# Hybrid encoder layer: weight sums formed once and kept in DRAM, one product copied to its own tile, splits reordered

## The chip, the cores and the metric
The kernel runs on one core of a Trainium2 chip. The time is the device time of one execution in microseconds (us); lower is better. The engines are PE (TensorE, matrix products), DVE (VectorE), ACT (ScalarE), POOL (GpSimd) and SP (SyncE, which here only starts DMAs).

## What is computed
One layer for 2048 prompt tokens and 128 sample tokens (17 tiles of 128) with a width of 1024: attention and a pooling mixer, an output projection with LayerNorm, then a feed-forward part with a causal convolution of three taps along the tokens. The change lies in the last part:

```
up = x1 @ w_up                              # (1024) -> 2 * 2816
c = ext[0:T] * w_dw[0] + ext[1:T+1] * w_dw[1] + ext[2:T+2] * w_dw[2] + b_dw   # ext = [history, up]
a, b = split(c, 2)
ffn = (silu(a) * b) @ w_down                # 2816 -> 1024
x2 = LayerNorm(alpha * x1 + ffn + ple)
```

## The kernel before
**Precision.** Each fp32 operand is split into a high part (a copy rounded to fp32r, made by ScalarE) and a low part (the raw value minus the high part, made by VectorE or GpSimd). A product is three matmuls (lines 84 to 86): high with high, low with high, high with low.

**Blocks and periods.** `ffn` walks over three blocks of tokens, of 6, 6 and 5 tiles (blocks 0, 1, 2). In each block it walks over 22 slices `f` of 128 hidden features. One slice is a period. Even periods also hold the down projection (`downs`) of the pair of slices before, so the unit that repeats is a pair of periods. A period's up projection of two halves (`a` and `b`) is done as a Strassen scheme of seven products, named A11, A12, S2, S1, S3, S4, A22 in TensorE's order; each has 4 x 3 matmuls over half the block's columns (384 in blocks 0 and 1, 320 in block 2). In an even period the down projection stands between S3 and S4.

**Weights.** SP loads four pieces of raw weights per slice: A11, A12, S1 and A22, 256 KB each, into `w_raw`. GpSimd forms S3 = A11 - S1, S1 = S1 + A22, S2 = S1 - A11 and S4 = A12 - S2 (`combine`, lines 2671 to 2682), and does so again in each block. ScalarE makes the seven high parts (`weights`, line 2775), VectorE the seven low parts (line 2949).

**Down weights.** Per pair four pieces, d0 to d3, pass one after the other through the single buffer `d_raw`: SP loads one (line 2561), ScalarE makes its high part (`down_highs`, line 2784), GpSimd its low part (`down_lows`, line 2688), and only then SP loads the next. TensorE's `downs` waits for d3's low part.

**From the products to the hidden values.** ScalarE copies products out of PSUM (`copy` 0 to 3, line 2800) into `up_a` and `up_b`; VectorE adds the others (`join` 0 to 3, line 2967). Copy 0 takes A11 and is what S2 waits for, copy 1 takes S2 and is what S3 waits for, copy 2 takes S3 and is what A22 waits for, copy 3 takes A22. After join 3 (which needs S4), ScalarE starts the convolution (`begin`, line 2835), VectorE adds two taps for each half (`convolve`, line 2979), ScalarE applies Silu (line 2852), VectorE multiplies (`gate`, line 2990), ScalarE makes the high part of the result (line 2860), VectorE the low part. Copy 0 of slice f + 1 writes into `up_a`, which the convolution of slice f still reads, so it waits for it:

```
act.wait_ge(conv, per_f(pb, pf, 4, 1 if s == 0 else 3))
act.wait_ge(prod, per_f(b, f, PRODUCTS, j))
```

**Order.** Nothing is scheduled by a planner: each engine runs its own queue in the order in which `period`, `even_loads` and `odd_loads` are written, and waits on semaphores. In ScalarE's `period` the rest of the slice before (`finish_up`: begin, copy 3, begin) comes first, then the carry into `up_a`, the high part of A22, Silu, in odd periods the high part of d1, copy 0, and then the rest. The high part of d3 and then that of S4 end an odd period.

**Other places.** Between blocks the sums and LayerNorm of the block before are finished, and its tiles are stored and reloaded. The phase before (`mix`) prepares slice 0 of block 0 ahead.

## Time and profile before
| | us |
|---|---|
| median of 3 executions | 3293.91 (3289.79 to 3296.38) |
| the profiled execution | 3302.04 |
| its span, first to last instruction | 3300.3 |
| PE busy | 2918.2 (88%) |
| VectorE busy | 2228.4 (68%) |
| ScalarE busy | 1478.7 (45%) |
| GpSimd busy | 1417.7 (43%) |
| mean granted TensorE clock | 0.937 |

The feed-forward part begins at 1442 us of the span and fills the rest. Its steady parts are about 1548 to 2024 (block 0), 2172 to 2649 (block 1) and 2788 to 3217 (block 2); between them lie the turns from one block to the next. Busy shares are means over stages: which wait ends last has to be read in each stage.

### The profile page before, as it was taken

How to read it: one execution, taken by the hardware profiler on the slowest of the kernel's cores; microseconds unless marked ns; L12 is line 12 of the kernel's file. 1: busy time of each engine (PE TensorE's matmuls, PEld its weight loads, DVE VectorE, ACT ScalarE, POOL GpSimd, SP SyncE). 2: the span in 40 equal slices, each digit the busy share in tenths (PEclk: the TensorE clock that was granted, in tenths of full speed). 3: DMA queues.
4: the chain of work that ended last, by engine and by line, in shares of the span. 5: the costliest groups of instructions: out<-in, count | busy, mean ns of one | idle time of the engine just before them, and what ended most of it. 6: DMA issues, size and time to landing. Idle time of an engine off the chain costs nothing. (4 is left out here: it accounts for less than half of the span.)

```text
span 3300.3 us, 47350 instructions
## 1 busy us (share of the span) xinstructions
PE 2918.2 (88%) x14597; PEld 2540.4 (77%) x14597; DVE 2228.4 (68%) x3062; ACT 1478.7 (45%) x2981; POOL 1417.7 (43%) x1023
## 2 busy tenths in 40 slices
PE   8998999999998999978989997689989867878776
PEld 6887777777776888867888887678888866777775
DVE  5544767787764444456676777867777787677776
ACT  4333557777772222233343444334434344444442
POOL 5432645676664443353233334533333363233332
PEclk9997989999999999988999999899999988889898
DMA  3226541222134322343121213212112123121111
GB/s 132 90 70 135 171 133 36 46 51 50 43 122 137 106 95 99 109 146 106 54 67 47 73 55 124 91 69 73 54 60 64 51 98 131 54 70 62 55 64 47
DMA packets 203178, 275.58 MB, mean 84 GB/s; under 512 B 63376, under 2 KB 106096, under 8 KB 201680
## 3 DMA queue, kind: packets, MB, share of 16 engines
q1 hardware_dynamic: 203056, 274.08, 27.1%
q8 instruction: 61, 1.00, 0.1%
q14 instruction: 61, 0.50, 0.0%
HBM read 211.45 MB, written 62.56 MB: 83 GB/s over the span
## 5 line engine op out<-in xcount | busy, mean ns | idle before, releaser
L2949 DVE TENSOR_TENSOR mx_w_lo<-ff_w_raw,mx_w_hi 128x512 fp32r<-128x512 f32 x390 | 323.4, 840 | 98.2 <-ACT mx_w_hi L2775 94.3
L84 PE MATMUL ff_u<-mx_odd,mx_w_hi 128*128 128x384 f32 (+1 forms) x264 | 118.2, 448 | 234.0 <-ACT ff_up_a L2800 234.0
L3003 DVE TENSOR_TENSOR ho_raw<-ho_raw,ff_d 128x512 f32<-128x512 f32 x264 | 169.3, 684 | 183.9 <-PE ff_d L86 162.7
L2775 ACT ACTIVATE mx_w_hi<-ff_w_raw 128x512 fp32r<-128x512 f32 x390 | 242.9, 623 | 85.3 <-PE ff_uy L86 44.5
L2688 POOL TENSOR_TENSOR mx_odd<-ff_d_raw,mx_odd 128x512 fp32r<-128x512 f32 x66 | 107.0, 1621 | 395.6 <-ACT mx_odd L2784 395.6
L84 PEld LDWEIGHTS ff_u<-mx_odd,mx_w_hi 128*128 128x128 f32 x264 | 67.2, 254 | 253.4 <-ACT ff_up_a L2800 188.8
L1566 POOL TENSOR_TENSOR at_p_lo<-at_p,at_p_hi 128x512 fp32r<-128x512 f32 (+2 forms) x160 | 188.1, 1176 | 162.6 <-ACT at_p_hi L1603 160.8
L2671 POOL TENSOR_TENSOR ff_w_raw<-ff_w_raw 128x512 f32<-128x512 f32 x65 | 98.7, 1519 | 369.5 <-DMA ff_w_raw<-in_w_ffn_p 368.2
L2784 ACT ACTIVATE mx_odd<-ff_d_raw 128x512 fp32r<-128x512 f32 x66 | 41.1, 623 | 450.7 <-PE ff_d L86 440.0
L1596 ACT ACTIVATE at_p<-at_s 128x512 f32<-128x512 f32 (+1 forms) x320 | 170.2, 532 | 108.7 <-PE at_s L1792 55.2
L1708 DVE TENSOR_TENSOR at_p_lo<-at_p,at_p_hi 128x512 fp32r<-128x512 f32 (+1 forms) x160 | 188.6, 1179 | 43.1 <-ACT at_p_hi L1603 42.1
L2979 DVE SCALAR_TENSOR_TENSOR ff_cv_a<-ff_up_a,ff_taps,ff_cv_a 128x768 f32<-128x768 f32 (+1 forms) x132 | 197.5, 1496 | 27.3 <-ACT ff_cv_a L2835 11.2
L1603 ACT ACTIVATE at_p_hi<-at_p 128x512 fp32r<-128x512 f32 (+1 forms) x320 | 179.0, 560 | 0.0
L84 PE MATMUL ff_d<-mx_odd,ff_h_hi 128*128 128x512 f32 x364 | 144.8, 398 | 38.1 <-issue 20.9
L2979 DVE SCALAR_TENSOR_TENSOR ff_cv_b<-ff_up_b,ff_taps,ff_cv_b 128x768 f32<-128x768 f32 (+1 forms) x132 | 166.2, 1259 | 7.8 <-DVE ff_cv_b L2979 2.4
L1679 DVE TENSOR_REDUCE at_neg_max<-mx_m 128x1 f32<-128x512 f32 (+2 forms) x214 | 128.3, 604 | 46.9 <-PE mx_m L1755 26.0
L86 PE MATMUL ff_d<-mx_odd,ff_h_hi 128*128 128x512 f32 x364 | 143.9, 395 | 0.0
L85 PE MATMUL ff_d<-mx_odd,ff_h_lo 128*128 128x512 f32 x364 | 143.9, 395 | 0.0
L1810 PE MATMUL at_o<-at_p_hi,at_v_one 128*66 128x512 f32 (+1 forms) x320 | 119.4, 373 | 3.4 <-DVE at_p_lo L1708 2.2
L2682 POOL TENSOR_TENSOR ff_w_raw<-ff_w_raw 128x512 f32<-128x512 f32 x65 | 99.5, 1531 | 46.5 <-DVE mx_w_lo L2949 41.7
L3003 DVE TENSOR_TENSOR ff_y<-ff_y,ff_d 128x512 f32<-128x512 f32 x110 | 70.6, 684 | 71.7 <-PE ff_d L86 71.7
L1812 PE MATMUL at_o<-at_p_hi,at_v_lo 128*64 128x512 f32 (+1 forms) x320 | 115.4, 361 | 0.0
(550 smaller groups left out, 10224.8 us busy)
## 6 DMA issues: line engine op xcount, KB each, us to landing
ff_w_raw<-in_w_ffn_p SPq DMA_DIRECT2D x260, 256.0 KB, 3.0
ff_d_raw<-in_w_ffn_p SPq DMA_DIRECT2D x132, 256.0 KB, 2.6
ho_raw<-in_x SPq DMA_DIRECT2D x17, 512.0 KB, 4.1
mx_m_raw<-scratch_mix_t SPq DMA_DIRECT2D x17, 512.0 KB, 5.2
scratch_x_t<-mx_work SPq DMA_DIRECT2D x17, 512.0 KB, 2.6
scratch_y<-mx_work SPq DMA_DIRECT2D x17, 512.0 KB, 2.9
ho_raw<-in_x_t SPq DMA_DIRECT2D x32, 256.0 KB, 3.3
mx_work<-in_w_mix_p SPq DMA_DIRECT2D x16, 512.0 KB, 4.2
```

The lines of the kernel that those rows point to most:

```text
L84: pe.matmul(out, lh, rh, start=first, stop=False, **kw)
L85: pe.matmul(out, ll, rh, start=False, stop=False, **kw)
L86: return pe.matmul(out, lh, rl, start=False, stop=last, **kw)
L1566: pool.tensor_tensor(p_lo[:, e % H_RING, 0:b - a], p[:, e % P_RING, 0:b - a], f32(p_hi[:, e % H_RING, 0:b - a]), ALU.subtract).then_inc(lo ...
L1596: act.activation(p[:, i % P_RING, 0:b - a], ps_s[i % S_BANKS][:, 0:b - a], ACT.Exp).then_inc(expd, 1)
L1603: act.activation(p_hi[:, i % H_RING, 0:b - a], p[:, i % P_RING, 0:b - a], ACT.Copy).then_inc(hid, 1)
L1679: dve.tensor_reduce(neg_max[:, tile % 4, c:c + 1], ps_m[n % M_BANKS][:, 0:peak_width(n)], AX.X, ALU.max, negate=True).then_inc(reduced, 1)
L1708: dve.tensor_tensor(p_lo[:, e % H_RING, 0:b - a], p[:, e % P_RING, 0:b - a], f32(p_hi[:, e % H_RING, 0:b - a]), ALU.subtract).then_inc(lo_ ...
L2775: act.activation(w[j][0], raw, ACT.Copy).then_inc(whi, 1)
L2949: dve.tensor_tensor(w[j][1], raw, f32(w[j][0]), ALU.subtract).then_inc(wlo_dve, 1)
L2979: op = dve.scalar_tensor_tensor(out[:, 0:pw], up[s][:, k:k + pw], tap, out[:, 0:pw], ALU.mult, ALU.add)
L3003: dve.tensor_tensor(y[t][:, H[i]], y[t][:, H[i]], ps_d[2 * (t % 2) + i][:, :], ALU.add)\
```

## The change
The sums S3, S1, S2 and S4 are formed in block 0 only. They are stored in a DRAM tensor `kept_sums` (four stores of 256 KB per slice, slice 0 by `mix`), and blocks 1 and 2 load them from there (four loads of sums in place of the load of raw S1, with A11, A12 and A22 as before). In blocks 1 and 2 the low parts of S3 and S4 are made by GpSimd and no longer by VectorE. A11's product is copied into a tile of its own, `first`, and join 0 adds from it. ScalarE's order changes: the high part of S4 moves into `finish_up` behind copy 3, copy 0 stands ahead of d1's high part, and d3's high part moves from the end of the odd period to behind copy 0 of the even period that follows. In block 0 VectorE makes S4's low part after the gate. GpSimd's order is written anew (`even`, `odd`). SP's queue interleaves stores and loads. In the diff `even` and `combine` are GpSimd's, the `k == 0` case is ScalarE's `copy`, the last line VectorE's `period`. The wait for the constants and T1's high part move behind the first products of block 0.

```
-POOL_W = ()
-DVE_W = tuple(j for j in range(PRODUCTS) if j not in POOL_W)
+SUMS = (S3, S1, S2, S4)
+POOL_W = ((), (S3, S4), (S3, S4))
+DVE_W = tuple(tuple(j for j in range(PRODUCTS) if j not in POOL_W[b]) for b in range(3))
...
+            def store_sums(f, roles):
...
+                for j in roles:
+                    sp.wait_ge(combined, sum_n(0, f, SUMS.index(j)))
...
+                    sp.dma_start(kept(f, j), w_raw[:, j, :]).then_inc(sums_out[j], 16)
...
             def even_loads(b, f, p, at_next, at_d):
...
-                nb, nf = following(b, f, 2)
-                load_down(b, p, at_d, 0)
-                if nb < 3:
-                    load_up(nb, nf, p + 1 if nb == b else 0, 0, at_next, (A11, A22, A12, S1))
-                load_down(b, p, at_d, 1)
+                if b == 0:
+                    store_sums(f + 1, (S3, S1, S2))
+                next_loads(b, f, p, 0, at_next, (A11, A22))
+                load_down(b, p, at_d, 0)
+                if b == 0:
+                    store_sums(f + 1, (S4,))
+                next_loads(b, f, p, 0, at_next, (S2, A12, S1, S3))
+                load_down(b, p, at_d, 1)
+                next_loads(b, f, p, 0, at_next, (S4,))
...
+            def even(b, f, p):
...
+                if b == 0:
+                    if not (isinstance(f, int) and f == 0):
+                        combine(0, f + 1, p, 1, (0, 1, 2))
+                        down_lows(0, p - 1, (3,))
+                        combine(0, f + 1, p, 1, (3,))
+                    if not (isinstance(f, int) and f == FT - 2):
+                        combine(0, f + 2, p + 1, 0, (0, 1, 2))
+                    down_lows(0, p, (0,))
+                    if not (isinstance(f, int) and f == FT - 2):
+                        combine(0, f + 2, p + 1, 0, (3,))
+                else:
+                    if not (isinstance(f, int) and f == 0):
+                        down_lows(b, p - 1, (3,))
+                    weight_low(b, f + 1, S3)
+                    if not at_end(b, p):
+                        down_lows(b, p, (0,))
+                    weight_low(b, f + 1, S4)
...
+                if k == 0:
+                    act.wait_ge(joined, per_f(pb, pf, 4, 0))
+                else:
+                    act.wait_ge(conv, per_f(pb, pf, 4, 1 if s == 0 else 3))
...
                 carry_out(b, f, p, i, 0)
                 copy(b, f, par, 3)
+                if nb < 3:
+                    weights(nb, nf, (S4,))
                 begin(b, f, p, i, 1)
...
                     activate(*before[:4])
+                copy(b, f, i, 0)
                 if i == 1:
                     down_highs(b, p, (0, 1) if at_end(b, p) else (1,))
-                copy(b, f, i, 0)
+                elif before is not None:
+                    down_highs(before[0], before[2], (3,))
...
-                    weights(b, f, (A22,), par)
+                    weights(b, f, (S4, A22), par)
```

The first place is ScalarE at the step from an odd to an even period (slices 1 and 2 of block 1). `ff_d_raw` is d3 here, `ff_w_raw` a weight; L2775 and L2857 are high parts of weights, L2835 and L2923 `begin`, L2852 and L2943 Silu, L2800 and L2888 copies, L2885 copy 0. Before:

```order
L2775 ACTIVATE mx_w_hi<-ff_w_raw 128x512 [waits ff_prod,ff_combined]
L2784 ACTIVATE ho_hi<-ff_d_raw 128x512 [waits ff_down,ff_d_in]
L2775 ACTIVATE mx_w_hi<-ff_w_raw 128x512 [waits ff_prod,ff_combined]
L2835 ACTIVATE ff_cv_a<-ff_up_a,ff_taps 128x768 [waits ff_hlo,ff_joined]
L2819 ACTIVATE ff_carry<-ff_up_a 128x2
L2800 ACTIVATE ff_up_b<-ff_u 128x6x64 [waits ff_prod,ff_conv]
L2835 ACTIVATE ff_cv_b<-ff_up_b,ff_taps 128x768 [waits ff_mul,ff_copied,ff_joined]
L2819 ACTIVATE ff_carry<-ff_up_b 128x2
L2809 ACTIVATE ff_up_a<-ff_carry 128x2 [waits ff_carried,ff_conv]
L2775 ACTIVATE ho_hi<-ff_w_raw 128x512 [waits ff_prod,ff_raw_in22_0]
L2852 ACTIVATE ff_cv_a<-ff_cv_a 128x768 [waits ff_conv]
L2800 ACTIVATE ff_up_a<-ff_u 128x6x64 [waits ff_prod,ff_conv]
```

Now:

```order
L2857 ACTIVATE mx_w_hi<-ff_w_raw 128x512 [waits ff_prod,ff_sums_in4]
L2923 ACTIVATE ff_cv_a<-ff_up_a,ff_taps 128x768 [waits ff_hlo,ff_joined]
L2907 ACTIVATE ff_carry<-ff_up_a 128x2
L2888 ACTIVATE ff_up_b<-ff_u 128x6x64 [waits ff_prod,ff_conv]
L2857 ACTIVATE mx_w_hi<-ff_w_raw 128x512 [waits ff_prod,ff_sums_in5]
L2923 ACTIVATE ff_cv_b<-ff_up_b,ff_taps 128x768 [waits ff_mul,ff_copied,ff_joined]
L2907 ACTIVATE ff_carry<-ff_up_b 128x2
L2897 ACTIVATE ff_up_a<-ff_carry 128x2 [waits ff_carried,ff_conv]
L2857 ACTIVATE ho_hi<-ff_w_raw 128x512 [waits ff_prod,ff_raw_in22_0]
L2943 ACTIVATE ff_cv_a<-ff_cv_a 128x768 [waits ff_conv]
L2885 ACTIVATE ff_first<-ff_u 128x384 [waits ff_prod,ff_joined]
L2866 ACTIVATE ho_hi<-ff_d_raw 128x512 [waits ff_down,ff_d_in]
```

d3's high part stood ahead of the first `begin` and now stands behind copy 0; S4's high part (the row that waits for `ff_sums_in5`) stood ahead of the first `begin` too and now stands between copy 3 and the second `begin`. Copy 0 itself still stands behind Silu and behind the carry into `up_a`.

The second place is GpSimd in the last pair of block 1. L2671 to L2682 are the four sums, L2688 is a down piece's low part. Before:

```order
L2671 TENSOR_TENSOR ff_w_raw<-ff_w_raw 128x512 [waits ff_raw_in3,ff_wlo_dve,ff_raw_in0,ff_combined]
L2674 TENSOR_TENSOR ff_w_raw<-ff_w_raw 128x512 [waits ff_raw_in22_1,ff_combined]
L2676 TENSOR_TENSOR ff_w_raw<-ff_w_raw 128x512 [waits ff_combined]
L2682 TENSOR_TENSOR ff_w_raw<-ff_w_raw 128x512 [waits ff_wlo_dve,ff_raw_in1,ff_combined]
L2671 TENSOR_TENSOR ff_w_raw<-ff_w_raw 128x512 [waits ff_raw_in3,ff_wlo_dve,ff_raw_in0,ff_combined]
L2674 TENSOR_TENSOR ff_w_raw<-ff_w_raw 128x512 [waits ff_raw_in22_0,ff_combined]
L2676 TENSOR_TENSOR ff_w_raw<-ff_w_raw 128x512 [waits ff_combined]
L2688 TENSOR_TENSOR mx_odd<-ff_d_raw,mx_odd 128x512 [waits ff_dhi]
L2682 TENSOR_TENSOR ff_w_raw<-ff_w_raw 128x512 [waits ff_wlo_dve,ff_raw_in1,ff_combined]
L2688 TENSOR_TENSOR mx_odd<-ff_d_raw,mx_odd 128x512 [waits ff_dhi]
L2688 TENSOR_TENSOR ff_d_own<-ff_d_raw,ff_d_own 128x512 [waits ff_dhi]
L2688 TENSOR_TENSOR ho_lo<-ff_d_raw,ho_hi 128x512 [waits ff_dhi]
```

Now, where L2752 is a down piece's low part and L2716 the low part of S3 or S4:

```order
L2752 TENSOR_TENSOR ho_lo<-ff_d_raw,ho_hi 128x512 [waits ff_dhi]
L2716 TENSOR_TENSOR mx_w_lo<-ff_w_raw,mx_w_hi 128x512 [waits ff_whi]
L2752 TENSOR_TENSOR mx_odd<-ff_d_raw,mx_odd 128x512 [waits ff_dhi]
L2716 TENSOR_TENSOR mx_w_lo<-ff_w_raw,mx_w_hi 128x512 [waits ff_whi]
L2752 TENSOR_TENSOR mx_odd<-ff_d_raw,mx_odd 128x512 [waits ff_dhi]
L2752 TENSOR_TENSOR ff_d_own<-ff_d_raw,ff_d_own 128x512 [waits ff_dhi]
L2716 TENSOR_TENSOR mx_w_lo<-ff_w_raw,mx_w_hi 128x512 [waits ff_whi] x2
```

The eight sums of a pair are gone, four low parts have come. In block 0 the sums stay, and the pair's first three no longer wait behind d3's low part; the last pair of block 0 begins like this now (L2733 to L2746 are the sums):

```order
L2733 TENSOR_TENSOR ff_w_raw<-ff_w_raw 128x512 [waits ff_wlo_dve,ff_raw_in3,ff_sums_out4,ff_raw_in0,ff_combined]
L2736 TENSOR_TENSOR ff_w_raw<-ff_w_raw 128x512 [waits ff_raw_in22_1,ff_combined]
L2740 TENSOR_TENSOR ff_w_raw<-ff_w_raw 128x512 [waits ff_sums_out2,ff_wlo_dve,ff_combined]
L2752 TENSOR_TENSOR ho_lo<-ff_d_raw,ho_hi 128x512 [waits ff_dhi]
L2746 TENSOR_TENSOR ff_w_raw<-ff_w_raw 128x512 [waits ff_wlo_dve,ff_sums_out5,ff_raw_in1,ff_combined]
L2752 TENSOR_TENSOR mx_odd<-ff_d_raw,mx_odd 128x512 [waits ff_dhi] x2
L2752 TENSOR_TENSOR ff_d_own<-ff_d_raw,ff_d_own 128x512 [waits ff_dhi]
```

Ahead of each sum there is a new wait, for the store of the sum before it in the same buffer (`ff_sums_out`).

## Rows read from the trace of the kernel before
**Rows 1.** Waits of TensorE: start, block 0, turn 0 to 1, block 1, block 2.
```profile
PE ff_u L84 <- ACT ff_up_a L2800: 23.1, 3, 10.3
...
PE ff_u L84 <- ACT ff_up_a L2800: 42.8, 19, 3.7
...
PE ff_u L84 <- ACT ff_up_a L2800: 17.2, 3, 9.3
...
PE ff_u L84 <- ACT ff_up_a L2800: 44.2, 19, 4.5
...
PE ff_u L84 <- ACT ff_up_a L2800: 77.4, 17, 8.0
```

**Rows 2.** Timeline of TensorE: four S2 products, idle time before each in brackets.
```profile
1918.14 0.44 PE L84 MATMUL ff_u<-mx_odd,mx_w_hi 128*128 128x384 f32 x1 [1.11 <-ACT ff_up_a L2800]
...
1936.55 0.69 PE L84 MATMUL ff_u<-mx_odd,mx_w_hi 128*128 128x384 f32 x1 [3.55 <-ACT ff_up_a L2800]
...
2940.88 0.42 PE L84 MATMUL ff_u<-mx_odd,mx_w_hi 128*128 128x320 f32 x1 [2.12 <-ACT ff_up_a L2800]
...
2961.39 0.64 PE L84 MATMUL ff_u<-mx_odd,mx_w_hi 128*128 128x320 f32 x1 [7.92 <-ACT ff_up_a L2800]
```

**Rows 3.** Windows after two of them: length, TensorE busy (count), granted clock.
```profile
2961.40:2966.40 5.00, 5.00 (x19) 0.50 0.25 72
...
1937.00:1942.00 5.00, 5.00 (x17) 0.50 0.02 5
```

**Rows 4.** Timeline, block 2, even period: VectorE, GpSimd, ScalarE.
```profile
2949.04 0.54 DVE L2967 TENSOR_TENSOR ff_up_a<-ff_up_a,ff_uz 128x256 f32<-128x256 f32 x2
...
2953.14 1.75 DVE L2979 SCALAR_TENSOR_TENSOR ff_cv_a<-ff_up_a,ff_taps,ff_cv_a 128x512 f32<-128x512 f32 x1
...
2959.09 0.74 DVE L2979 SCALAR_TENSOR_TENSOR ff_cv_b<-ff_up_b,ff_taps,ff_cv_b 128x512 f32<-128x512 f32 x1
...
2961.29 0.82 DVE L2990 TENSOR_TENSOR ff_cv_a<-ff_cv_a,ff_cv_b 128x640 f32<-128x640 f32 x1
...
2951.38 1.29 POOL L2688 TENSOR_TENSOR ho_lo<-ff_d_raw,ho_hi 128x512 fp32r<-128x512 f32 x1 [3.88 <-ACT ho_hi L2784]
2952.63 1.71 POOL L2671 TENSOR_TENSOR ff_w_raw<-ff_w_raw 128x512 f32<-128x512 f32 x1
...
2950.67 0.63 ACT L2784 ACTIVATE ho_hi<-ff_d_raw 128x512 fp32r<-128x512 f32 x1 [3.11 <-DMA ff_d_raw<-in_w_ffn_p]
...
2951.73 0.80 ACT L2835 ACTIVATE ff_cv_a<-ff_up_a,ff_taps 128x512 f32<-128x512 f32 x1
```

**Rows 5.** Timeline, block 2, odd period: VectorE, ScalarE.
```profile
2984.72 0.55 DVE L2967 TENSOR_TENSOR ff_up_a<-ff_up_a,ff_uz 128x256 f32<-128x256 f32 x2 [0.47 <-PE ff_uz L86]
...
2985.53 0.82 ACT L2835 ACTIVATE ff_cv_a<-ff_up_a,ff_taps 128x512 f32<-128x512 f32 x1 [0.17 <-issue]
...
2991.04 0.61 ACT L2784 ACTIVATE mx_odd<-ff_d_raw 128x512 fp32r<-128x512 f32 x1
```

**Rows 6.** Timeline, products of 384 columns: VectorE, GpSimd, ScalarE.
```profile
1912.76 2.77 DVE L2979 SCALAR_TENSOR_TENSOR ff_cv_a<-ff_up_a,ff_taps,ff_cv_a 128x768 f32<-128x768 f32 x2 [0.57 <-ACT ff_cv_a L2835]
...
1916.61 1.02 DVE L2979 SCALAR_TENSOR_TENSOR ff_cv_b<-ff_up_b,ff_taps,ff_cv_b 128x768 f32<-128x768 f32 x1 [0.15 <-DVE ff_cv_b L2979]
1917.66 0.96 DVE L2990 TENSOR_TENSOR ff_cv_a<-ff_cv_a,ff_cv_b 128x768 f32<-128x768 f32 x1
...
1926.79 0.56 DVE L2967 TENSOR_TENSOR ff_up_a<-ff_up_a,ff_uz 128x384 f32<-128x384 f32 x1 [0.31 <-PE ff_uz L86]
...
1930.39 4.00 DVE L2979 SCALAR_TENSOR_TENSOR ff_cv_a<-ff_up_a,ff_taps,ff_cv_a 128x768 f32<-128x768 f32 x2
...
1917.79 1.99 POOL L2688 TENSOR_TENSOR mx_odd<-ff_d_raw,mx_odd 128x512 fp32r<-128x512 f32 x1 [4.23 <-ACT mx_odd L2784]
...
1928.98 1.02 ACT L2835 ACTIVATE ff_cv_a<-ff_up_a,ff_taps 128x768 f32<-128x768 f32 x1
```

**Rows 7.** DMA issues of the page: size, median us to landing.
```profile
ff_d_raw<-in_w_ffn_p SPq DMA_DIRECT2D x132, 256.0 KB, 2.6
```

194 lines of the change are left out of this document (121 added, 73 removed).

## Prediction
> **What bounds the kernel now.** I first split TensorE's waits by stage, since nothing of the change touches the span before the feed-forward part, apart from four stores. In all stages of it one wait stands out: S2 waits for ScalarE's copy 0 [rows 1]. It cost 42.8 us in the steady part of block 0 and 44.2 us in block 1, 19 times each, so 9.5 pairs of periods each; 77.4 us in 17 waits in block 2; 23.1 at the start and 17.2 in one turn. The timeline of TensorE shows the pattern [rows 2]: with 384 columns an odd period waits 1.11 us and an even one 3.55, with 320 columns 2.12 and 7.92. So a pair waits 4.7 us in blocks 0 and 1 and 10.0 us in block 2.
>
> The stalls cost a second time. After the long ones the granted clock stood at 0.50, that is at 1.2 instead of 2.4 GHz: 17 matmuls in 5 us and 19 in 5 us [rows 3]. Half of at least 5 us is lost there, 2.5 us a pair. The first matmul after a stall shows which stalls did this: 0.69 and 0.64 us after 3.55 and 7.92 us of idling, but 0.44 and 0.42 after 1.11 and 2.12 [rows 2]. In blocks 0 and 1 not every long stall ends at the low clock for so long, so I count 2 us there and 2.3 in block 2.
>
> Why is copy 0 late? Block 2, even period [rows 4]: join 3 starts at 2949.04, but `begin` only at 2951.73, because d3's high part waited for its DMA until 2950.67. The first convolution then took from 2953.14 to 2959.09, 5.95 us, while the second, of the same four instructions and the gap between taps, took 2.2 (2959.09 to 2961.29). The difference is GpSimd, which formed its sums from 2952.63 on: the two engines take turns. The same shows with 384 columns [rows 6]: two taps take 4.00 us under sums and 2.77 beside one of them, where one tap alone takes 1.02; and d1's low part, ready at 1917.79 while the gate ran, lasted 1.99.
>
> In the words of the Trainium skill, SBUF — State Buffer, Who interferes with whom: a VectorE instruction with two SBUF inputs contends with a GpSimd instruction that reads SBUF, and the loser stands still for the whole instruction. The rows above agree (5.95 against 2.2 us).
>
> **What the separate tile does.** Copy 0 no longer waits for the convolution, but it still stands behind the carry into `up_a` and Silu, which wait for it. So `first` alone gives nothing; the order around it does.
>
> **Block 2, a pair.** Even period: 7.92 us of stall. In the undisturbed case `begin` follows join 3 by 0.81 us (2984.72 to 2985.53 [rows 5]), here by 2.69; d3's and S4's high parts are gone from there: 1.9 us less. Without sums the convolution falls from 5.95 to 2.2: 3.75 less. That leaves 2.3. Odd period: 2.12 us; copy 0 ahead of d1's high part gives 0.6 (0.61 [rows 5]), and the one sum that slowed the convolution about 0.4, an estimate (with 384 columns 2.77 stood against 2 x 1.02). That leaves 1.1. Together 3.4 us in place of 10.0, and no slow clock, if nothing new is in the way: 12.3 - 3.4 = 8.9 us gained.
>
> Something is. S4's high part now ends while the first convolution runs, and GpSimd makes the low part at once: 1.3 us of the port (1.29 [rows 4], the low part of a piece of the same size). If it slips in between the two taps, where VectorE waits for its own semaphore, the convolution ends 1.2 us later, in both periods. Besides, d1's low part comes later (copy 0 stands ahead of it, the gate too), so that d2, loaded only after it (2.6 us to landing, [rows 7]), copy 2 and VectorE's joins follow some 0.4 us later in the odd period. Then the pair waits 1.1 + 1.2 and 2.3 + 1.2 + 0.4, 6.2 us, the longer stall is 3.9 and still drops the clock, some 1.8 us. 12.3 - 8.0 = 4.3 us gained. Bounds 4.3 and 8.9; I take 5.5, nearer the low one, since S4's high part falls on the gap by the rows. Times 9.5 pairs (8.5 of the rows and the last): 52 us.
>
> **Block 1, a pair.** Odd: copy 0 loses d1's 0.6 and the sum's 0.7 (2.77 against 2 x 1.02), so the stall of 1.11 goes. Even: join 3 at 1926.79, `begin` at 1928.98 [rows 6]; 0.7 after the join would do, 1.5 less; the taps 4.00 against 2.1, 1.9 less; 0.15 us stays of 3.55. But GpSimd's two low parts (S4's, then a down piece's) now fall between the second convolution's taps and ahead of the gate. The gate began at 1917.66; after two turns of 1.3 us, less what the earlier convolution gains, it begins about 1.9 later; copy 1 stands behind it in ScalarE's queue, while S2 itself ends 1.1 earlier. Copy 1 had time to spare before, about as much as one turn of the port and half of another; S3 then waits about 1.2 us in each period, an estimate. Sum: 4.7 + 2.0 removed, 2.4 + 0.15 added, 4.2 gained, 6.6 if the port is free. 9.5 x 4.2 = 40 us.
>
> **Block 0, a pair.** The sums stay. GpSimd can't form S4's sum until VectorE has made S4's low part of the slice before, now behind the gate, and d1's low part queues behind that sum: two turns of the port, about 2.6 us, later than 1917.79. d2's landing, its high part and copy 2 shift with it, and A22, which waits for copy 2, stands 1.7 us (2.6 less an estimated 0.9 of slack); join 3 is some 2.5 us late. In the even period `begin` gains 1.5, but the sums still fall on the convolution, and d3's low part now stands between them and S4: I get 3.1 us ahead of S2 and 2.6 ahead of S3. 7.4 us and a slow stretch now and then, against 4.7 + 2.0. The four stores per slice go through SP behind waits that are over by then; their 2.6 us or so hide behind the down projection, and if that cover were gone they would come on top. I count +0.7 us a pair, +7 in all, with bounds of -2 and +4 a pair (-19, +38).
>
> **The rest.** In each turn S2's waits are of the same make (17.2 us in three), DMAs of tokens and outputs bound what is left: 8 us each, 16 together. The start waits 23.1 us for copy 0, but the token splits on GpSimd and d2's late DMA follow right behind: 4 us. The stores at the end of `mix` stand ahead of a wait on the last output anyway: 0.
>
> **Sum.** -52 - 40 + 7 - 16 - 4 = -105 us. The trace's own execution took 3302.0 us (span 3300.3), so a profiled one would take 3197; it lies 8 us above the median of 3293.9, from which I predict 3189 us.
>
> **Rivals.**
> The port stays free: GpSimd's low parts start while a tap runs and wait for its end, or fall into joins, which read PSUM and show no slowing. For it: the second case is as near as 0.1 us. Then block 2 gives 8.9 x 9.5 = 85, block 1 6.6 x 9.5 = 63, block 0 19, the turns 25, the start 4: 196 us, 3098 us. Chance 0.18.
>
> The gain is half eaten: block 0 pays its +38, and in the other blocks the low parts meet every convolution and gate (30 each), turns 12: 38 - 30 - 30 - 12 = -34 us, 3260 us. Against it: the sums, eight per pair, do weigh more than four low parts. Beside this stands the Trainium skill, Perfetto Trace Analysis, Optimizing Scalar/DVE Operations: moving work between VectorE and GpSimd "might not help", because they share a port. Taken alone it makes the move of the two low parts worthless; no run here shows it yet. Chance 0.17.
>
> Slower: the down pieces' chain. d1, d2 and d3 follow one another through one buffer and one SP queue, and that queue now also waits for sums, stores and S4's low part, with 9 or 10 transfers of 256 KB per period in place of 6. If d2 lands later by x, copy 2, join 3 and the next S2 are late by x in some 30 of the 33 pairs. It decides at 105 / 30 = 3.5 us over the 2.6 of now; at 4.5 us the kernel takes 3189 + 135 = 3324. Against it: the DMA engines are mostly idle. Chance 0.08. Between it and the half-eaten case lies no measurable change: 0.03.
>
> **Numbers.** The forecast has 0.54. The range reaches from the free port to the half-eaten gain: 3095 to 3262, leaving out the slower end and little else. 0.2% (6.6 us) is about what a measurement can tell here. Faster 0.89, within 0.2% 0.03, slower 0.08.
>
> **What the profile after would show.** S2's waits for copy 0 in block 2 of 2.3 and 3.9 us (1.1 and 2.3 if the port is free); in block 1 almost none, but waits of S3 for copy 1 of about 1.2; in block 0 waits of A22 for copy 2. `begin` 0.8 us after join 3 in even periods. The first convolution of block 2 at 3.4 us, or at 2.2. The granted clock of blocks 1 and 2 nearer 1. Wrong it would be if S2 waited for anything else than copy 0, such as a load of a sum, or if d2 landed late enough to hold copy 2 in blocks 1 and 2.

## The result and the profile after
The changed kernel takes 3185.7 us (median of 4 executions, 3183.7 to 3193.2) against 3294.0 of before: ratio 0.9677, 95% interval 0.9658 to 0.9695. Its profiled execution took 3193.2 us, with a span of 3191.4. The page, its first part:

```profile
span 3191.4 us, 47547 instructions
## 1 busy us (share of the span) xinstructions
PE 2892.4 (91%) x14597; PEld 2504.5 (78%) x14597; DVE 2122.7 (67%) x2974; ACT 1457.8 (46%) x2959; POOL 1271.7 (40%) x935
```

VectorE lost 106 us of work, GpSimd 146, TensorE waits less. Where the time went I read by stage, from TensorE's first matmul of S2 in an even period to the same one eight pairs later, in both traces:

| stage | before, us | after, us | difference | forecast for it |
|---|---|---|---|---|
| ahead of the feed-forward part | 1442.5 | 1444.2 | +1.7 | 0 |
| start, to the first steady pair | 124.1 | 115.9 | -8.2 | |
| block 0, 8 pairs | 423.4 | 429.5 | +6.0 | +5.6 |
| turn 0 to 1 | 201.7 | 194.0 | -7.6 | |
| block 1, 8 pairs | 423.3 | 386.5 | -36.8 | -33.6 |
| turn 1 to 2 | 193.6 | 180.1 | -13.6 | |
| block 2, 8 pairs | 408.6 | 362.4 | -46.2 | -44 |
| the end | 83.0 | 78.9 | -4.1 | |

The four stages without a forecast of their own were to give -33 together (start -4, turns -16, and the pairs that the eights leave out); they gave -33.5. (The product begins at 1566.66, 1990.06, 2191.71, 2615.04, 2808.68 and 3217.30 us before, at 1560.07, 1989.52, 2183.55, 2570.06, 2750.11 and 3112.49 after.) The waits of TensorE, by total, times and longest, in blocks 0, 1 and 2 (from 1500 to 2000, 2155 to 2600 and 2725 to 3120 us):

```profile
PE ff_u L84 <- ACT ff_up_b L2888: 23.5, 10, 11.7
PE ff_d L84 <- DVE ff_h_lo L3092: 17.8, 9, 2.5
PE ff_u L84 <- ACT ff_first L2885: 15.6, 9, 1.8
...
PE ff_u L84 <- ACT ff_first L2885: 19.4, 16, 1.3
...
PE ff_u L84 <- ACT ff_first L2885: 41.4, 18, 3.1
```

They answer to [rows 1]: S2 still waits for copy 0 in blocks 1 and 2, but 19.4 and 41.4 us in place of 44.2 and 77.4. Block 0 has two new waits, of A22 for copy 2 and of the down projection for the low part of the hidden values. The 11.7 us of A22 belong to the start, at 1500; in the steady part it waits 1.2 to 1.5 us. The timeline of TensorE shows one of each kind, the idle time in brackets, as [rows 2] did:

```profile
1820.99 0.44 PE L84 MATMUL ff_u<-ff_x_own,ho_hi 128*128 128x384 f32 x1 [1.30 <-ACT ff_up_b L2888]
...
1829.32 0.45 PE L84 MATMUL ff_u<-mx_odd,mx_w_hi 128*128 128x384 f32 x1 [1.79 <-ACT ff_first L2885]
...
1838.67 0.49 PE L84 MATMUL ff_d<-mx_odd,ff_h_hi 128*128 128x512 f32 x1 [1.27 <-DVE ff_h_lo L3092]
...
2361.43 0.44 PE L84 MATMUL ff_u<-mx_odd,mx_w_hi 128*128 128x384 f32 x1 [1.17 <-ACT ff_first L2885]
...
2377.51 0.44 PE L84 MATMUL ff_u<-mx_odd,mx_w_hi 128*128 128x384 f32 x1 [1.25 <-ACT ff_first L2885]
...
2961.32 0.42 PE L84 MATMUL ff_u<-mx_odd,mx_w_hi 128*128 128x320 f32 x1 [2.13 <-ACT ff_first L2885]
...
2976.58 0.64 PE L84 MATMUL ff_u<-mx_odd,mx_w_hi 128*128 128x320 f32 x1 [2.68 <-ACT ff_first L2885]
```

With 320 columns an odd period waits 2.13 us now and an even one 2.68, or 2.27 in other pairs. What the clock did behind the last two of these rows (length, TensorE busy, granted clock), behind two more waits of S2 in block 2 (2.13 us before 2825.20, 2.27 us before 2841.59), and in block 1 as a whole:

```profile
2961.30:2966.30 5.00, 4.98 (x34) 1.00 0.24 76
2976.60:2981.60 5.00, 5.00 (x24) 0.66 0.10 32
...
2825.20:2830.20 5.00, 5.00 (x23) 0.66 0.25 82
2841.59:2846.59 5.00, 5.00 (x34) 1.00 0.11 34
...
2190.00:2578.00 388.00, 369.75 (x1927) 1.00 0.31 98
```

In block 1 the low clock is gone. In block 2 the clock stayed at 1.00 (2.4 GHz) behind one wait of 2.13 us, and behind another of the same length its mean over the next 5 us was 0.66, so for most of them it stood at 1.2 GHz. Behind 2.27 us both occur too; behind all waits of 2.68 us and more in this block it was 0.66. The length of the wait just before does not settle it.

Why copy 0 still comes late in block 2, even period (VectorE, GpSimd, ScalarE):

```profile
2923.93 0.54 DVE L3064 TENSOR_TENSOR ff_up_a<-ff_up_a,ff_uz 128x256 f32<-128x256 f32 x2
2926.17 0.75 DVE L3076 SCALAR_TENSOR_TENSOR ff_cv_a<-ff_up_a,ff_taps,ff_cv_a 128x512 f32<-128x512 f32 x1 [1.70 <-ACT ff_cv_a L2925]
...
2927.32 1.69 DVE L3076 SCALAR_TENSOR_TENSOR ff_cv_a<-ff_up_a,ff_taps,ff_cv_a 128x512 f32<-128x512 f32 x1
...
2929.20 0.74 DVE L3076 SCALAR_TENSOR_TENSOR ff_cv_b<-ff_up_b,ff_taps,ff_cv_b 128x512 f32<-128x512 f32 x1
...
2927.17 1.30 POOL L2716 TENSOR_TENSOR mx_w_lo<-ff_w_raw,mx_w_hi 128x512 fp32r<-128x512 f32 x1 [2.47 <-ACT mx_w_hi L2857]
...
2924.80 0.82 ACT L2923 ACTIVATE ff_cv_a<-ff_up_a,ff_taps 128x512 f32<-128x512 f32 x1 [1.74 <-DVE ff_up_a L3064]
...
2930.96 0.42 ACT L2885 ACTIVATE ff_first<-ff_u 128x320 f32<-128x320 f32 x1
```

This is [rows 4] now: `begin` follows join 3 by 0.87 us in place of 2.69, and the first convolution takes from 2926.17 to 2929.20, 3.0 us in place of 5.95. Its second tap takes 1.69 where the first takes 0.75: S4's low part on GpSimd began 0.15 us ahead of it. Copy 0 stands behind. In block 1 the same turn of the port falls on the same place (3.11 us for two taps, 2.17 undisturbed), and the gate is free:

```profile
2372.22 3.11 DVE L3076 SCALAR_TENSOR_TENSOR ff_cv_a<-ff_up_a,ff_taps,ff_cv_a 128x768 f32<-128x768 f32 x2 [1.61 <-ACT ff_cv_a L2923]
2375.25 2.17 DVE L3076 SCALAR_TENSOR_TENSOR ff_cv_b<-ff_up_b,ff_taps,ff_cv_b 128x768 f32<-128x768 f32 x2
2377.46 0.96 DVE L3087 TENSOR_TENSOR ff_cv_a<-ff_cv_a,ff_cv_b 128x768 f32<-128x768 f32 x1
...
2373.22 1.29 POOL L2716 TENSOR_TENSOR mx_w_lo<-ff_w_raw,mx_w_hi 128x512 fp32r<-128x512 f32 x1 [2.87 <-ACT mx_w_hi L2857]
```

In block 0 the sums start when their loads have landed, before the second convolution is through. They stretch its last tap, the gate (0.96 undisturbed) and the low parts behind it, and the low part of the hidden values comes last:

```profile
1827.08 2.95 DVE L3076 SCALAR_TENSOR_TENSOR ff_cv_b<-ff_up_b,ff_taps,ff_cv_b 128x768 f32<-128x768 f32 x2
1830.07 1.92 DVE L3087 TENSOR_TENSOR ff_cv_a<-ff_cv_a,ff_cv_b 128x768 f32<-128x768 f32 x1
1831.91 1.77 DVE L3043 TENSOR_TENSOR mx_w_lo<-ff_w_raw,mx_w_hi 128x512 fp32r<-128x512 f32 x1
...
1837.46 0.95 DVE L3092 TENSOR_TENSOR ff_h_lo<-ff_cv_a,ff_h_hi 128x768 fp32r<-128x768 f32 x1
...
1827.95 1.27 POOL L2733 TENSOR_TENSOR ff_w_raw<-ff_w_raw 128x512 f32<-128x512 f32 x1 [6.56 <-DMA ff_w_raw<-in_w_ffn_p]
1829.39 1.78 POOL L2736 TENSOR_TENSOR ff_w_raw<-ff_w_raw 128x512 f32<-128x512 f32 x1 [0.17 <-POOL ff_w_raw L2733]
```

### The profile page after: what moved, and what is told of

It is laid out like the page before. It is cut to its first block and busy times, and to the rows that moved or that the text cites. A ratio compares the mean times of both kernels' runs of the same rounds, so it can differ in the third digit from the quotient of the medians.

```text
span 3191.4 us, 47547 instructions
## 1 busy us (share of the span) xinstructions
PE 2892.4 (91%) x14597; PEld 2504.5 (78%) x14597; DVE 2122.7 (67%) x2974; ACT 1457.8 (46%) x2959; POOL 1271.7 (40%) x935
## 5 line engine op out<-in xcount | busy, mean ns | idle before, releaser
L3043 DVE TENSOR_TENSOR mx_w_lo<-ff_w_raw,mx_w_hi 128x512 fp32r<-128x512 f32 x302 | 269.5, 908 | 35.9 <-ACT mx_w_hi L2857 35.6
L2752 POOL TENSOR_TENSOR mx_odd<-ff_d_raw,mx_odd 128x512 fp32r<-128x512 f32 x66 | 96.3, 1458 | 447.0 <-ACT mx_odd L2866 447.0
L2857 ACT ACTIVATE mx_w_hi<-ff_w_raw 128x512 fp32r<-128x512 f32 x390 | 241.5, 622 | 27.0 <-PE ff_uy L86 25.0
L3076 DVE SCALAR_TENSOR_TENSOR ff_cv_a<-ff_up_a,ff_taps,ff_cv_a 128x768 f32<-128x768 f32 (+1 forms) x132 | 165.7, 1255 | 100.8 <-ACT ff_cv_a L2923 60.3
L2716 POOL TENSOR_TENSOR mx_w_lo<-ff_w_raw,mx_w_hi 128x512 fp32r<-128x512 f32 x88 | 124.2, 1411 | 261.4 <-ACT mx_w_hi L2857 260.7
L84 PE MATMUL ff_d<-mx_odd,ff_h_hi 128*128 128x512 f32 x364 | 148.7, 409 | 57.0 <-DVE ho_raw L3100 19.7
L84 PE MATMUL ff_u<-mx_odd,mx_w_hi 128*128 128x384 f32 (+1 forms) x264 | 100.2, 380 | 100.3 <-ACT ff_first L2885 100.3
L84 PEld LDWEIGHTS ff_u<-mx_odd,mx_w_hi 128*128 128x128 f32 x264 | 55.5, 210 | 117.8 <-ACT ff_first L2885 97.8
L86 PE MATMUL ff_d<-mx_odd,ff_h_hi 128*128 128x512 f32 x364 | 146.5, 402 | 0.0
L3076 DVE SCALAR_TENSOR_TENSOR ff_cv_b<-ff_up_b,ff_taps,ff_cv_b 128x768 f32<-128x768 f32 (+1 forms) x132 | 138.8, 1052 | 10.1 <-DVE ff_cv_b L3076 2.4
L84 PEld LDWEIGHTS ff_d<-mx_odd,ff_h_hi 128*128 128x128 f32 x364 | 70.8, 194 | 77.3 <-issue 40.9
L2923 ACT ACTIVATE ff_cv_a<-ff_up_a,ff_taps 128x768 f32<-128x768 f32 (+1 forms) x66 | 63.3, 959 | 137.7 <-DVE ff_up_a L3064 135.9
```

The lines of the kernel that those rows point to most:

```text
L84: pe.matmul(out, lh, rh, start=first, stop=False, **kw)
L86: return pe.matmul(out, lh, rl, start=False, stop=last, **kw)
L2857: act.activation(w[j][0], raw, ACT.Copy).then_inc(whi, 1)
L3043: dve.tensor_tensor(w[j][1], raw, f32(w[j][0]), ALU.subtract).then_inc(wlo_dve, 1)
L3076: op = dve.scalar_tensor_tensor(out[:, 0:pw], up[s][:, k:k + pw], tap, out[:, 0:pw], ALU.mult, ALU.add)
```

## The experiments
Each time is a ratio to the kernel before on the same chip; the changed kernel's is 0.9677. The table gives for all of them the lengths of a pair, from the starts of one product over several pairs, in us. The code cuts are shortened: `...` stands for lines left out, cases at the first and last slices of a block are left out too, and the remarks behind `#` are no part of the code.

| kernel | ratio (95% interval) | block 0 | block 1 | block 2 |
|---|---|---|---|---|
| before | 1 | 53.0 | 52.9 | 51.1 |
| changed | 0.9677 (0.9658 to 0.9695) | 53.7 | 48.5 | 45.4 |
| before_order | 0.9870 (0.9853 to 0.9887) | 51.3 | 51.3 | 49.1 |
| old_order | 0.9870 (0.9855 to 0.9886) | 56.0 | 50.7 | 47.8 |
| copy0_in_up_a | 0.9651 (0.9638 to 0.9665) | 53.2 | 48.5 | 45.5 |
| lows_vector | 0.9648 (0.9633 to 0.9662) | 53.2 | 48.7 | 45.7 |
| s4_behind | 0.9688 (0.9673 to 0.9703) | 53.0 | 48.6 | 45.5 |
| behind_d2_first | 0.9676 (0.9660 to 0.9692) | 53.5 | 48.1 | 45.9 |
| d3_low_first | 0.9612 (0.9596 to 0.9628) | 51.4 | 48.5 | 45.3 |
| hidden_low_early | 0.9602 (0.9586 to 0.9618) | 51.5 | 48.5 | 45.5 |
| copy0_ahead | 0.9538 (0.9505 to 0.9571) | 53.2 | 46.5 | 42.9 |
| copy0_block0 | 0.9553 (0.9537 to 0.9569) | 52.9 | 46.3 | 42.9 |
| copies_ahead | 0.9502 (0.9479 to 0.9526) | 52.2 | 45.6 | 42.9 |
| copies_ahead_plain | 0.9503 (0.9487 to 0.9519) | 52.2 | 45.6 | 43.0 |

Pairs of the same code differ by up to 0.7 us between runs in block 0, since a wait of 1.25 or of 2.5 us alternates there without a fixed pattern.

### The order alone, and all but the order
**before_order**, on the kernel before:

```
-                    weights(b, f, (A22,), par)          # VectorE, behind the gate
+                    weights(b, f, (S4, A22), par)
...
                 copy(b, f, par, 3)                       # ScalarE, finish_up
+                weights(nb, nf, (S4,))
...
-                if i == 1: down_highs(b, p, (1,))        # period
-                copy(b, f, i, 0)
+                copy(b, f, i, 0)
+                if i == 1: down_highs(b, p, (1,))
+                elif before is not None: down_highs(before[0], before[2], (3,))
...
-                    down_highs(b, p, (3,) if i == 1 else (0,))   # end of period
-                    weights(nb, nf, (S4,))
+                    down_highs(b, p, (0,))
```

> Edit: the kernel before with ScalarE's new order alone: S4's high part behind copy 3, copy 0 (still into up_a) ahead of d1's high part, d3's behind copy 0 of the even period that follows, and VectorE's low part of S4 behind the gate. The sums are formed in every block, nothing is stored, GpSimd's order is that of before, so the sums of the odd slice stand behind d3's low part. Nothing is left out. Theory A (the order carries nearly all of it, since it takes d3's DMA away from begin and, by way of d3's low part, the sums away from the first convolution): the first convolution of block 2 falls from 5.95 to about 2.2 us in even periods, S2 waits 1.5 to 2.5 us there in place of 7.9: 0.967 to 0.975 of before. Theory B (the stored sums are needed for it: the sums meet the convolution in this order too): begin gains 1.9 us in block 2 and 1.5 in block 1 in even periods, the convolution stays at 5 to 6 us: about 32 us, 0.990. Theory C (the sums, later than before, hold up S2's high part and by it copy 2, join 3 and the next begin): 1.0 or more.

Block 2, even period, VectorE and GpSimd:

```profile
2919.46 0.75 DVE L2983 SCALAR_TENSOR_TENSOR ff_cv_a<-ff_up_a,ff_taps,ff_cv_a 128x512 f32<-128x512 f32 x1 [1.70 <-ACT ff_cv_a L2837]
...
2921.62 0.75 DVE L2983 SCALAR_TENSOR_TENSOR ff_cv_b<-ff_up_b,ff_taps,ff_cv_b 128x512 f32<-128x512 f32 x1
...
2924.57 1.78 DVE L2953 TENSOR_TENSOR mx_w_lo<-ff_w_raw,mx_w_hi 128x512 fp32r<-128x512 f32 x1
...
2924.39 1.41 POOL L2688 TENSOR_TENSOR ho_lo<-ff_d_raw,ho_hi 128x512 fp32r<-128x512 f32 x1 [8.70 <-ACT ho_hi L2784]
2925.76 1.72 POOL L2671 TENSOR_TENSOR ff_w_raw<-ff_w_raw 128x512 f32<-128x512 f32 x1
```

No theory as it stood: the convolution did fall to 2.2 us (2919.46 to 2921.62), with the sums formed as before, since they queue behind d3's low part, which now comes behind copy 0. But all four then lie on VectorE's low parts, A22 waits 2.4 us for copy 2 and the down projection up to 2.4 for the low part of the hidden values, and half of what the convolution wins is lost. Theory A's mechanism holds, its size does not.

**old_order**, the changed kernel with ScalarE's order of before:

```
-                    weights(nb, nf, (S4,))               # finish_up
...
-                copy(b, f, i, 0)                         # period
                 if i == 1: down_highs(b, p, (1,))
-                elif before is not None: down_highs(before[0], before[2], (3,))
+                copy(b, f, i, 0)
...
-                if i == 0: down_highs(b, p, (0,))
+                down_highs(b, p, (3,) if i == 1 else (0,))
+                weights(nb, nf, (S4,))
```

> Edit: ScalarE's order is that of before: d1's high part ahead of copy 0, d3's and then S4's high part at the end of an odd period, ahead of the first begin; the stored sums, the tile first and GpSimd's low parts stay. Nothing is left out. Theory A (the order carries a large part): in even periods begin waits again for d3's DMA, 1.5 to 2.4 us, and S4's and d3's low parts both fall on the first convolution; in odd periods S4's low part is made before the convolution, which wins 0.9, and d1's high part costs 0.6. S2 waits 5 to 6 us in even and 1.8 in odd periods of block 2, plus 3 us a pair there, plus 2 in block 1, plus 1 in block 0: about 57 us, 3243 us, 0.985 of before. Theory B (all the gain comes from the sums that GpSimd no longer forms): 3180 to 3195 us, 0.967.

Theory A: 0.987, with waits of S2 of 4.96 and 1.72 us in block 2. The two parts give 1.3% each alone and 3.2% together. The 1.3% of old_order is a sum of two signs: its pair is 3.0 us longer than before in block 0, and 2.2 and 3.3 us shorter in blocks 1 and 2. I read the rest so: the order keeps d3's DMA off `begin` and the sums off the convolution, and only stored sums keep them off what stands behind it as well.

### The tile and the offload
**copy0_in_up_a**:

```
-                if k == 0:
-                    act.wait_ge(joined, per_f(pb, pf, 4, 0))
-                else:
-                    act.wait_ge(conv, per_f(pb, pf, 4, 1 if s == 0 else 3))
+                act.wait_ge(conv, per_f(pb, pf, 4, 1 if s == 0 else 3))
...
-                    act.activation(first[:, 0:HALVES[b]], ps_x[par][:, 0:HALVES[b]], ACT.Copy).then_inc(copied, 1)
...
-                    op = dve.tensor_tensor(dst, held if k == 0 else dst, src, ALU.add)
+                    op = dve.tensor_tensor(dst, dst, src, ALU.add)
```

> Edit: A11's product is copied straight into up_a again, behind the wait for the convolution, and join 0 adds in place; the order of ScalarE, the stored sums and GpSimd's low parts stay. Nothing is left out. Theory A (the tile of its own gives nothing where copy 0 stands behind the carry into up_a and Silu, which wait for the same convolution): S2's waits are the same within 0.1 us, 3184 to 3192 us, 0.967 to 0.969 of before. Theory B (the tile carries part of the gain): S2 waits 1 to 2 us longer in each of the 66 periods, 3250 us or more.

Theory A: no loss that can be measured, S2's waits are 2.19 and 2.33 us where they were 2.13 and 2.27.

**lows_vector**:

```
-POOL_W = ((), (S3, S4), (S3, S4))
+POOL_W = ((), (), ())
```

> Edit: the low parts of S3 and S4 go back from GpSimd to VectorE in blocks 1 and 2, S4's behind the gate as in block 0. Nothing is left out. Theory A (the offload costs, since S4's low part stands between two taps): the taps of the first convolution fall to 0.75 us each in block 2, S2 waits about 1.0 us less in every period and the clock stays up, minus 3.9 us a pair in block 2 and minus 1.9 in block 1, while VectorE's two low parts of 0.68 us hide behind TensorE's products: 3131 us, 0.951 of before. Theory B (the offload pays, part of the measured gain comes from it): VectorE's joins and the low part of the hidden values come 0.7 to 1.4 us later in every period, and that shows as waits for them: 3200 to 3215 us, 0.973.

**s4_behind**:

```
-                    weights(nb, nf, (S4,))               # finish_up, now for block 0 only
...
+                if b > 0:                                # period, behind copy 0 and d1 (d3)
+                    weights(b, f, (S4,))
...
-                    weight_low(b, f + 1, S4)             # GpSimd, even; odd likewise
+                    weight_low(b, f, S4)                 # behind d3's (d1's) low part
```

> Edit: in blocks 1 and 2 the high part of S4 moves from between copy 3 and the second begin to behind copy 0 and d1's (d3's) high part, and GpSimd makes S4's low part behind that of d1 (d3). Nothing is left out. Theory A (the port): in the changed kernel the second tap of the first convolution takes 1.69 us in both periods of block 2, beside one tap of 0.75, because S4's low part (1.30 us) lies exactly there. So both taps take 0.75 now, S2 waits 1.2 us in odd and 1.3 to 1.7 in even periods of block 2 (2.13 and 2.3 to 2.7 in the changed kernel), about 0.3 in block 1 (1.17 and 1.25), and the stretches at a granted clock of 0.66 behind S2 go: 3.9 us a pair in block 2, 1.9 in block 1, together 55 us: 3131 us, 0.951 of before. Theory B (not the port): the tap lasts 1.69 us for a cause of its own, and the waits stay: 3186 us, 0.967. Theory C (the port only moves): two low parts in a row behind the gate hold up VectorE's own low parts, the low part of the hidden values comes 1 to 2 us later and the down projection waits for it: 3170 to 3190 us.

In both, both taps took 0.75 us and S2 waited 1.20 us in odd periods, as Theory A has it; but neither came near its 0.951, since in both the gain was given back in the same pair. In lows_vector and s4_behind S2 in even periods waited 3.05 and 2.34 us, A22 0.7 to 1.4 and 1.6 to 2.1. The wait of the down projection that Theory C names did not come in s4_behind; lows_vector lies between its two theories. What came late is seen in block 2, odd period, of s4_behind (GpSimd, SP, ScalarE, TensorE):

```profile
2924.56 1.48 POOL L2754 TENSOR_TENSOR mx_odd<-ff_d_raw,mx_odd 128x512 fp32r<-128x512 f32 x1 [6.74 <-ACT mx_odd L2870]
2926.00 1.75 POOL L2718 TENSOR_TENSOR mx_w_lo<-ff_w_raw,mx_w_hi 128x512 fp32r<-128x512 f32 x1
...
2927.99 0.33 SPq L2596 DMA_DIRECT2D ff_w_raw<-scratch_sums  x1
2928.67 0.33 SPq L2606 DMA_DIRECT2D ff_d_raw<-in_w_ffn_p  x1
...
2931.46 0.63 ACT L2870 ACTIVATE ff_d_own<-ff_d_raw 128x512 fp32r<-128x512 f32 x1 [3.69 <-DMA ff_d_raw<-in_w_ffn_p]
...
2933.05 0.41 PE L84 MATMUL ff_u<-ff_x_own,ho_hi 128*128 128x320 f32 x1 [1.74 <-ACT ff_up_b L2892]
```

d1's low part ended at 2926.04. d2's load started at 2928.67, for SP's queue had the load of S4's sum ahead of it, which waited for S4's low part to 2927.75. d2's high part, copy 2 behind it and A22 followed. In the changed kernel S4's low part, early and in the way of a tap, cleared that queue. In lows_vector the same queue acts, less: VectorE's low part of S4 ends at 2919.94, the load of S4's sum starts at 2920.18 and d2's at 2920.85, 1.5 us behind d1's low part, and VectorE then stands idle for 1.31 us, for a high part that ScalarE makes behind d2's. To take the queue out of s4_behind:

**behind_d2_first**, s4_behind and in SP's queue:

```
-                next_loads(b, f, p, 0, at_next, (S4,))       # end of even_loads
...
                 load_down(b, p, at_d, 2)                     # odd_loads
+                next_loads(b, f - 1, p, 0, at_next, (S4,))
```

> Edit: s4_behind, and besides SP's load of S4's sum, which stood ahead of d2's load in SP's queue, stands behind it. Nothing is left out. What s4_behind showed: both taps fell to 0.75 us and S2 waited 1.20 us in odd periods as forecast, but A22 now waited 1.75 for copy 2 and S2 2.34 in even periods; d1's low part ended at 2926.04 and d2's load started only at 2928.67, 0.7 behind the load of S4's sum, which waits for S4's low part (ended at 2927.75). Theory A (S4's low part so early was what kept SP's queue clear for d2; the queue takes back what the port gives): with the load of S4 out of the way d2's load starts 0.25 us after d1's low part, copy 2 comes 2.4 us earlier, A22's wait goes and S2's in even periods falls to 1.3 to 1.7 us; 3.7 us a pair in block 2 and 1.9 in block 1: 0.951 to 0.955 of before. Theory B (join 3 is late for VectorE's own work, its two low parts of 1.79 us behind the gate): A22's wait goes, but S2's in even periods stays above 2.2: 0.960 to 0.964. Theory C (the queue plays no part): 0.969 as s4_behind.

A22's wait is gone, so the queue was what held it; but S2 in even periods waits 3.85 us (VectorE, TensorE):

```profile
2920.99 2.38 DVE L3049 TENSOR_TENSOR mx_w_lo<-ff_w_raw,mx_w_hi 128x512 fp32r<-128x512 f32 x2
...
2925.47 0.54 DVE L3070 TENSOR_TENSOR ff_up_a<-ff_up_a,ff_uz 128x256 f32<-128x256 f32 x2
...
2932.03 0.63 PE L84 MATMUL ff_u<-mx_odd,mx_w_hi 128*128 128x320 f32 x1 [3.85 <-ACT ff_first L2889]
```

Theory B in its mechanism (its time was too low, the run stayed at 0.9676): VectorE comes to join 3 at 2925.47, 2.6 us after the last matmul of S4's product (2922.60 to 2922.91), since its low parts now meet GpSimd's twice more: one takes 1.78 us in place of 0.68, two together 2.38 in place of 1.28. In none of the three places tried is the low part of S4 free for VectorE. In the changed kernel an odd period of block 2 is one chain of VectorE, from join 3 at 2908.80 to join 3 at 2923.93 (window: length, busy time and count of PE, PEld, DVE, ACT, POOL, clock):

```profile
2908.80:2923.93 15.13, 13.00 (x89) 12.74 (x88) 13.17 (x23) 10.74 (x30) 5.12 (x5) 1.00 0.32 103
```

It works for 13.17 of 15.13 us, and 1.63 of the rest is `begin`. With GpSimd's low part moved (s4_behind, behind_d2_first) or taken back (lows_vector) the same stretch takes 16.3 to 17.1 us. So the offload of the two low parts gave nothing that can be seen in the time: of S4's, 0.68 us on VectorE is replaced by about 0.9 more at a tap. Whether it would still give nothing with d2's load ahead of S4's in lows_vector, where 1.31 us of idle time are to be had, was not run. The Trainium skill, Perfetto Trace Analysis, Optimizing Scalar/DVE Operations, says that offloading between these two "might not help", since they share a port; lows_vector at 0.9648 and the changed kernel at 0.9677 agree.

### What copy 0 can do with a tile of its own
**copy0_ahead**:

```
                     finish_up(*before)
+                copy(b, f, i, 0)
                 carry_in(b, f, p, i, 0)
...
-                copy(b, f, i, 0)
```

> Edit: in the changed kernel copy 0, which writes into its own tile first, moves ahead of the carry into up_a, the high part of A22 and Silu, to right behind the second begin. Nothing is left out. Only the separate tile allows this place. Theory A: copy 0 no longer waits for the convolution and S2's waits (2.13 and about 2.5 us in block 2, 1.17 and 1.25 in block 1) go; but copy 1 still stands behind the gate and the high part of the hidden values, so S3 now waits, 1.4 us in odd and 2.0 in even periods of block 2: 1 to 3 us a pair there, 0.5 in block 1, together 15 to 35 us: 0.957 to 0.962 of before. Theory B (copy 1 eats all of it): 0.967. Theory C (nothing stands in its place): 0.942.

Better than Theory A's range: in block 2 S3 waits 1.21 us in odd periods and 1.41 in even ones (1.4 and 2.0 forecast), S2 0.62 in even ones, and the clock stays at 1.00 over the pair (2883.96 to 2926.89). 0.9538 is 1.4% below the changed kernel, some 46 us, with one line moved. The gain lies in the even period, join 3 to join 3 (length, then TensorE, its weight loads, VectorE, ScalarE, GpSimd, clock):

```profile
2889.19:2916.92 27.73, 25.71 (x139) 22.54 (x138) 19.79 (x35) 10.99 (x30) 6.09 (x5) 1.00 0.36 114
2916.92:2932.07 15.15, 13.89 (x93) 13.36 (x92) 13.19 (x24) 10.86 (x30) 5.41 (x5) 1.00 0.33 103
```

The even period took 30.02 us in the changed kernel (2923.93 to 2953.95) and takes 27.73; the odd one stays at 15.15, with VectorE at work for 13.19 of it. The tile is worth nothing at the place where the change puts copy 0, and that much three operations earlier.

### Block 0
**d3_low_first**:

```
-                        combine(0, f + 1, p, 1, (0, 1, 2))
                         down_lows(0, p - 1, (3,))
-                        combine(0, f + 1, p, 1, (3,))
+                        combine(0, f + 1, p, 1)
```

> Edit: in block 0 of the changed kernel GpSimd makes d3's low part ahead of the first three sums again, as the kernel before did, in place of between the third and the fourth. Nothing is left out. Theory A (block 0's loss is GpSimd's new order): in the changed kernel the sums start as soon as their loads have landed, 1.1 us before copy 0, and stretch the last tap and the gate (1.92 us where the gate alone takes 0.96); in before_order, where they stand behind d3's low part, the gate took 0.96 and a pair of block 0 51.4 us against 53.7, at a clock of 1.00 against 0.97. So the pair falls to 51.4 to 52.6 us: 11 to 23 us, 0.961 to 0.964 of before. Theory B (it is the stores or the loads that block 0 pays for): 0.967.

**hidden_low_early**:

```
-                    weights(b, f, (S4, A22), par)
+                    weights(b, f, (S4,))
+                    if par == 0 and b == 0: hidden_low(*before)
+                    weights(b, f, (A22,), par)
```

> Edit: in the even periods of block 0 of the changed kernel VectorE makes the low part of the hidden values right behind S4's low part, ahead of those of A22 and A11 and of join 0. Nothing is left out. Theory A: TensorE's down projection waits in block 0 for that low part (2.5 us in two pairs of three, 1.25 in the others; the first matmuls after it run at the low clock), since three low parts of 1.8 us, stretched by the sums on GpSimd, stand ahead of it. It ends about 3 us earlier now, the wait goes and the clock stays up: 2 to 3 us a pair, 20 to 30 us, 0.959 to 0.962 of before. Theory B (join 0 and join 1, late by then, hold copy 2 or A22 in their place): 0.966 to 0.969.

Theory A in both: 51.4 and 51.5 us a pair. Of the 2.3 us a pair that d3_low_first wins, TensorE's idle time gives about 1.0 (34.6 us in 8 pairs from 1569 to 1980, 42.1 in the changed kernel's) and the clock most of the rest (0.99 in place of 0.97). d3_low_first still stores the sums and still waits for them, so the stores are not what block 0 pays for; it has the pair of before_order, which stores nothing (51.3), and the same waits of A22 (1.24) and S2 (1.82).

### Together
**copy0_block0** is the three of them:

> Edit: copy0_ahead, hidden_low_early and d3_low_first together. Nothing is left out. The first gave 0.9538 of before and acts in all blocks, the second 0.9602 and acts in block 0 alone (0.0075 less than the changed kernel). Theory A (they add up): 0.9538 - 0.0075 - 0.004 = 0.942, with 0.939 to 0.947 for what d3's place gives beside the others. Theory B (in block 0 they take away the same wait, the one of the down projection): 0.950 to 0.954.

**copies_ahead** adds:

```
+                copy(b, f, i, 1)                         # ahead of product_hi and of A12's high part
                 product_hi(*before[:4])
...
-                if i == 1: down_highs(b, p, (2,))
...
                 copy(b, f, i, 2)
+                if i == 1: down_highs(b, p, (2,))
```

> Edit: copy0_block0, and besides copy 1 stands ahead of the high parts of the hidden values and of A12, and copy 2 ahead of d2's high part. Nothing is left out. In copy0_ahead what was left in block 2 were waits of S3 for copy 1 (1.21 and 1.41 us) and one of S2 for copy 0 (0.62), in a pair of 42.9 us. Theory A (ScalarE's order still bounds): those of S3 go, 2.6 us a pair in block 2, 0.7 in block 1: about 32 us less than copy0_block0, 0.932. Theory B (VectorE bounds an odd period: from one join 3 to the next it stood idle only 1.6 us of 15.1 in the changed kernel, and copy 1 has no part in that): TensorE waits as long at another place, such as S2 for copy 0 or S4 for join: 0.940 to 0.944, as copy0_block0.

**copies_ahead_plain** leaves hidden_low_early out again:

> Edit: copies_ahead without hidden_low_early, that is the changed kernel with copies 0, 1 and 2 ahead and, in block 0, d3's low part ahead of the sums. Nothing is left out. In block 0 copies_ahead took 52.2 us a pair: the down projection began early and then waited 3.05 us for VectorE's add of its second tile (the adds were queued behind joins and low parts that the sums stretch), and the clock fell to a mean of 0.96; d3_low_first, without the early low part, took 51.4 us with 4.8 us of waits (A22 1.24, S2 1.82, down projection 1.74) at a clock of 1.00. Theory A (ScalarE's order takes A22's and S2's waits away, one wait of about 1.7 us for the hidden values stays, the clock stays up): 48.4 to 50 us a pair in block 0, 23 to 39 us less than copies_ahead: 0.938 to 0.943 of before. Theory B (VectorE's work under the sums bounds block 0's even periods whatever the order): the down projection waits as much longer as the products win, 51 to 52 us: 0.947 to 0.951.

The three don't add up: 0.9553, no less than copy0_ahead alone (Theory B, just above its range). copies_ahead takes 0.5% more off, in blocks 0 and 1 alone (in block 2 as its Theory B has it; its time lies above both ranges), and the plain form is as fast (Theory B). Block 0 takes 52 to 53 us whether the low part of the hidden values is early or not: early, the down projection starts and stands still 3.05 us later for VectorE's add of its second tile; late, it waits 3.75 us ahead of its first matmul. TensorE in block 0 of copies_ahead and copies_ahead_plain, windows of one pair of block 2 and, of TensorE alone, of block 1:

The first three rows are of copies_ahead:

```profile
1828.75 0.80 PE L84 MATMUL ff_d<-mx_odd,ff_h_hi 128*128 128x512 f32 x1 [3.05 <-DVE ho_raw L3102]
...
2876.70:2919.58 42.88, 39.44 (x228) 35.90 (x228) 33.12 (x57) 21.61 (x60) 11.94 (x8) 1.00 0.36 110
...
2219.84:2266.30 46.46, 46.46 (x245) 1.00 0.33 108
```

The same wait of copies_ahead_plain:

```profile
1878.63 0.79 PE L84 MATMUL ff_d<-mx_odd,ff_h_hi 128*128 128x512 f32 x1 [3.75 <-DVE ff_h_lo L3094]
```

Block 2 stays at 42.9 us a pair when S3's waits go (S2 and the down projection wait in their place), at a clock of 1.00. Only block 1 has no wait of 0.5 us or more left: in a window there TensorE is busy for all of 46.46 us, and a pair takes 45.6. copies_ahead, 3129.9 us, and copies_ahead_plain, 3132.1, are the fastest kernels, 1.8% below the changed one.

## Why the prediction was right, step by step
The sum came out within 4 us, and each block's term within 3.2 us over its eight pairs. But in block 0 that is luck, in block 1 the waits that stayed were S2's and not S3's, and in block 2 I had picked 5.5 between bounds of 4.3 and 8.9.

- **Block 2** (5.5 us a pair forecast, 5.8 measured): right in mechanism, while the sum that went with it was 4.3. S4's low part did slip between the two taps, in both periods. Odd periods waited 2.13 us (forecast 2.3), even ones 2.27 to 2.7 (3.9): the convolution took 3.0 in place of 3.4, d2 was not 0.4 late, and I had started from a wait of 7.92 where the first pairs had 6.0 to 6.6. The clock still cost 1.8 us a pair (its mean over the pair from 2886.30 is 0.96 of 45.1 us), as forecast, though behind shorter waits. "The first matmul after a stall shows which stalls did this" was a wrong reading: in the kernel before, the one at 1566.66 took 0.44 us behind a wait of 3.53, and the clock over the 5 us from there was 0.66; here the one at 2825.20 took 0.41.
- **Block 1** (4.2 forecast, 4.4 to 4.6 measured): the step that failed is "GpSimd's two low parts now fall between the second convolution's taps and ahead of the gate", and with it S3's waits for copy 1, of which there is none. The turn fell between the taps of the first convolution, as in block 2, and cost S2 1.17 and 1.25 us: 2.4 together, the size that I had given to S3. The size was right by that chance; the removed 4.7 and 2.0 us were right by the rows.
- **Block 0** (+0.7 forecast, +0.7 measured): right by luck, as the eight pairs before and after show (length, TensorE busy, clock):

```profile
1566.66:1990.06 423.40, 386.09 (x1921) 0.95 0.19 59
...
1560.07:1989.52 429.45, 387.37 (x1921) 0.97 0.29 98
```

  I had put 7.4 us of waits against 4.7, and 2.0 us a pair that the clock gives back. TensorE is idle for 5.3 us a pair against 4.7, and busy for as long as before with the same number of matmuls, so the clock gave back nothing of use, though its mean rose from 0.95 to 0.97: two terms, each wrong by about 2 us, cancelled. Of the three waits A22's came (1.25 forecast as 1.7), with d1's low part behind S4's sum as written; S2's was 1.80 in place of 3.1; S3's did not come, but one of the down projection for the hidden values did (1.25 or 2.5), which I had not named. The cause of this part is GpSimd's order of the sums, shown by d3_low_first. A22's wait, which I gave to S4's low part behind the gate, is kept by before_order and d3_low_first; no run put that low part back alone, so its cause is argued.
- **The tile**: "`first` alone gives nothing" is shown by copy0_in_up_a. copy0_ahead shows the sentence that should have followed: it gives something as soon as copy 0 leaves Silu behind.
- **The free port** (0.18) and the half-eaten gain (0.17): the port was taken once per period, not at the gates; neither rival came.
- **The down pieces' chain** (0.08): d2's load did not come late in blocks 1 and 2. s4_behind shows that the rival was near: with S4's low part some 5 us later against `begin`, d2's load went out 2.6 us late, short of the 3.5 that I had put as its point, and cost A22 1.6 to 2.1 us.

What bounds the odd periods of block 2 is in part argued. For VectorE speaks that they stay at 15.1 to 15.3 us in copy0_ahead and copies_ahead, though TensorE's waits in them change, and that behind_d2_first, with more turns of the port, takes 16.3. But in s4_behind and lows_vector VectorE itself stood idle for 1.48 and 1.31 us, for a high part behind that of the late d2, and no run took work off VectorE. Even periods are not bounded by VectorE alone: in copies_ahead the one of block 2 from 2871.88 takes 27.70 us, VectorE works for 19.90 and waits for TensorE during the down projection. What bounds block 0 at 52 us is open.

## What to carry to other kernels
A copy that gets a buffer of its own gains nothing until it is also moved ahead of the instructions that still wait for the old one. When an early instruction looks like the culprit, see whose queue it clears before it is moved: here the same low part blocked a tap and let a DMA go. And where one engine is at work for nearly all of a period, moving the waits of the others about inside it gave nothing here; the 2.3 us of copy0_ahead came from the other period of the pair, where it had time to spare.

## What the hardware showed
- Where VectorE and GpSimd meet, the one that comes second is held up for much of what is left of the other's instruction: a tap of 0.75 us took 1.66 to 1.69 behind a low part of 1.3 us, a gate of 0.96 took 1.92, a low part of 0.68 took 1.76 to 1.79. VectorE's joins, with one operand in PSUM, took 0.54 us with or without a low part on GpSimd (2914.29, beside 2913.78 to 2915.53 in copies_ahead). The Trainium skill, SBUF — State Buffer, Who interferes with whom, says that a VectorE instruction with two SBUF inputs contends with a GpSimd instruction that reads SBUF, and that one with at most one SBUF input, outside the 2-port modes, does not; the rows agree.
- In block 2 of the changed kernel waits of the same length were followed by either clock: behind 2.13 us the mean over the next 5 us was 1.00 from 2916.20 and 0.66 from 2825.20, behind 2.27 us 1.00 from 2841.59 and 0.66 from 2886.30. Before, I had rows for 2.12 and 3.55 us alone, and took waits under 3 us to be free of this loss.
